# The norm chain of a two-layer diffusion backbone, spread over GpSimd, ScalarE and VectorE

## The diff under test

The multiplication by the root moves from VectorE to GpSimd, for both norms of both layers. Scale and shift stay on ScalarE. The high part moves from ScalarE (`activation` Copy) to VectorE (`tensor_copy`), which makes the low part behind it as before. The buffers `hf` are still two, so GpSimd waits for `h_ready` of the chunk two before (and in the second norm for its router matmul).

```diff
@@ gpsimd
+            def normed(l, which):
+                m, hf, rstd = T if which == 0 or l == 0 else LX, norm_h[which], norm_rstd[which]
+                pool.wait_ge(*after("x_rsqrt", l, which))
+                for k in range(KD):
+                    if which == 1 and k >= 2:
+                        pool.wait_ge(*after("logits", l, k - 2))
+                    if k >= 2:
+                        pool.wait_ge(*after("h_ready", l, which, k - 2))
+                    nc.gpsimd.tensor_tensor(hf[:, k % 2, 0:m], xT[:, k, 0:m], rstd[:, 0:m], ALU.mult).then_inc(*now("x_normed", l, which, k))
...
+                normed(l, 0)
+                normed(l, 1)
                 m2 = 2 * (T if l == 0 else LX)
                 pool.wait_ge(*after("picked", l))
@@ scalar
                         last.then_inc(*now("hf_ready", l, which, k))
-                        act.wait_ge(*after("hf_ready", l, which, k))
-                        f(h[:, k, 0, 0:m], hf[:, k % 2, 0:m], ACT.Copy).then_inc(*now("h_hi", l, which, k))
@@ vector
                 def normed(which):
-                    m, hf, rstd = T if which == 0 else n, norm_h[which], norm_rstd[which]
-                    dve.wait_ge(*after("x_rsqrt", l, which))
-
-                    def rest(k):
+                    m, hf = T if which == 0 else n, norm_h[which]
+                    for k in range(KD):
+                        dve.wait_ge(*after("hf_ready", l, which, k))
+                        nc.vector.tensor_copy(h[:, k, 0, 0:m], hf[:, k % 2, 0:m]).then_inc(*now("h_hi", l, which, k))
                         dve.wait_ge(*after("h_hi", l, which, k))
                         tt(h[:, k, 1, 0:m], hf[:, k % 2, 0:m], h[:, k, 0, 0:m], ALU.subtract).then_inc(*now("h_ready", l, which, k))
-
-                    for k in range(KD):
-                        if which == 1 and k >= 2:
-
-                            dve.wait_ge(*after("logits", l, k - 2))
-                        if k >= 2:
-                            dve.wait_ge(*after("h_ready", l, which, k - 2))
-                        tt(hf[:, k % 2, 0:m], xT[:, k, 0:m], rstd[:, 0:m], ALU.mult).then_inc(*now("x_normed", l, which, k))
-                        if k > 0:
-                            rest(k - 1)
-                    rest(KD - 1)
```

## The program it belongs to

```python
def rms_norm(x, g):
    xf = x.astype(jnp.float32)
    y = xf * lax.rsqrt(jnp.mean(xf * xf, axis=-1, keepdims=True) + EPS)
    return (y * g.astype(jnp.float32)).astype(x.dtype)

def modulate(x, g, shift, scale):
    return rms_norm(x, g) * (1 + scale) + shift

# in each layer, for the latent and the context tokens:
#   h = modulate(x, norm1_g, mod[0], mod[1]);  x = x + mod[2] * token_mixer(h, ...)
#   h = modulate(x, norm2_g, mod[3], mod[4]);  x = x + mod[5] * moe_ffn(h, ...)
```

## Baseline

| | before |
|---|---|
| time, median of 3 | 1850.41 us (1850.29 to 1854.4) |
| the profiled execution | 1850.74 us, span 1848.9 us |
| TensorE busy | 1454.0 us (79%) |
| VectorE busy | 1114.4 us (60%) |
| ScalarE busy | 996.2 us (54%) |
| GpSimd busy | 10.0 us (1%) |
| granted TensorE clock, mean | 0.876 |
| chain that ended last | PE 56%, DVE 17%, ACT 11%, DMA 10%, issue 4% |

### Its profile

How to read it: one execution, slowest core, us unless ns; L and a number is a source line. 1 busy time by engine, 2 the same in 40 slices (tenths; PEclk the granted TensorE clock), 3 DMA queues, 4 the chain that set the end, 5 groups by cost and what they waited for, 6 DMA issues and landing times.

```text
span 1848.9 us, 39348 instructions
## 1 busy us (share of the span) xinstructions
PE 1454.0 (79%) x16889; PEld 1075.1 (58%) x16890; DVE 1114.4 (60%) x1357; ACT 996.2 (54%) x1093; POOL 10.0 (1%) x20
## 2 busy tenths in 40 slices
PE   3576888989999768999998665768879966666764
PEld 1334655544444258999998333446658835666663
DVE  3634665532426375888885256347645657999983
ACT  3744654313323545888784137456435555888871
POOL 1000000000000000000000000000000000000000
PEclk9788799979999978999998766878889986988886
DMA  8321324301323012999993323224533523999980
GB/s 314 120 91 46 138 92 158 138 0 59 123 91 137 0 52 75 363 344 353 348 350 121 138 99 120 92 91 160 193 128 137 183 91 102 394 395 394 394 320 24
DMA packets 148564, 322.27 MB, mean 174 GB/s; under 512 B 4762, under 2 KB 16510, under 8 KB 148464
## 3 DMA queue, kind: packets, MB, share of 16 engines
q1 hardware_dynamic: 147296, 317.20, 47.8%
q0 software_dynamic: 1168, 3.61, 0.6%
HBM read 319.75 MB, written 1.05 MB: 174 GB/s over the span
## 4 chain that ended last, share of the span: by engine, by line
PE 56%; DVE 17%; ACT 11%; DMA 10%; issue 4%; DVEq 1%; SPq 0%; ACTq 0%
PE banks L466 55%; DVE wlo L1450 9%; DMA stage<-in_moe_w_up 9%; ACT whi L1034 5%; ACT arena L1034 4%; DVE arena L1450 4%; DVE arena L1458 1%; ACT L1034 1%; DMA stage<-in_w_mod 1%; ACT h L1034 1%; PE banks L1005 1%; PE banks L634 1%; DVE xT L1458 0%; DVEq L2010 0%; DVEq L2009 0%
## 5 line engine op out<-in xcount | busy, mean ns | idle before, releaser
L1450 DVE TENSOR_TENSOR wlo<-stage,whi 128x2048 bf16<-128x2048 f32 (+2 forms) x276 | 673.8, 2469 | 264.8 <-ACT whi L1034 264.5
L466 PE MATMUL banks<-arena,whi 128*128 128x144 bf16 (+3 forms) x6656 | 587.8, 226 | 113.8 <-DVE wlo L1450 89.7
L1034 ACT ACTIVATE whi<-stage 128x2048 bf16<-128x2048 f32 (+2 forms) x276 | 557.7, 2047 | 48.4 <-DMA stage<-in_moe_w_gate 19.0
L466 PEld LDWEIGHTS banks<-arena,whi 128*128 128x128 bf16 x6656 | 466.2, 103 | 154.1 <-issue 86.4
L466 PE MATMUL banks<-arena,wlo 128*128 128x144 bf16 (+3 forms) x3328 | 547.7, 226 | 1.1 <-issue 1.1
L1034 ACT ACTIVATE arena<-banks 128x512 f32<-128x512 f32 (+4 forms) x355 | 180.9, 534 | 500.8 <-PE banks L466 421.5
L466 PE MATMUL banks<-arena 128*128 128x128 bf16 (+8 forms) x1544 | 269.6, 337 | 95.5 <-DVE arena L1450 34.0
L466 PEld LDWEIGHTS banks<-arena,wlo 128*128 128x128 bf16 x3328 | 330.9, 103 | 19.7 <-issue 3.2
L466 PE MATMUL banks<-h,whi 128*128 128x512 bf16 (+1 forms) x1248 | 298.7, 333 | 35.8 <-DVE h L1450 34.1
L466 PEld LDWEIGHTS banks<-arena 128*128 128x128 bf16 (+4 forms) x1544 | 172.4, 155 | 170.9 <-issue 66.9
L466 PE MATMUL banks<-h,wlo 128*128 128x512 bf16 (+1 forms) x624 | 207.7, 333 | 0.0
(11 more groups left out here) (144 smaller groups left out, 821.8 us busy)
## 6 DMA issues: line engine op xcount, KB each, us to landing
stage<-in_moe_w_gate SPq DMA_DIRECT2D x64, 1024.0 KB, 8.7
stage<-in_moe_w_up SPq DMA_DIRECT2D x64, 1024.0 KB, 7.8
stage<-in_moe_w_down SPq DMA_DIRECT2D x64, 1024.0 KB, 7.8
stage<-in_w_mod SPq DMA_DIRECT2D x24, 2048.0 KB, 9.1
stage<-in_w_in SPq DMA_DIRECT2D x14, 2048.0 KB, 7.9
stage<-in_w_out SPq DMA_DIRECT2D x4, 2048.0 KB, 7.8
stage<-in_w_in SPq DMA_DIRECT2D x6, 1024.0 KB, 6.2
stage<-in_w_pa SPq DMA_DIRECT2D x4, 1024.0 KB, 5.0
```

What stands on the lines that cost most here:

```text
L466: return nc.tensor.matmul(o, a, b, start=start, stop=stop)
L1034: return nc.scalar.activation(o, i, func, **kw)
L1450: return nc.vector.tensor_tensor(o, a, b, op)
```

## Timing with the edit

New time over old: 1.0057, so slower.

| | before | changed |
|---|---|---|
| time, median | 1851.11 us of 6 (1849.88 to 1855.37) | 1862.63 us of 6 (1860.89 to 1864.3) |
| ratio | | 1.0057, 95% interval 1.0044 to 1.007 |
| the profiled execution, span | 1850.74 us, 1848.9 us | 1862.28 us, 1860.4 us |
| GpSimd busy | 10.0 us | 47.4 us |
| granted TensorE clock, mean | 0.876 | 0.868 |

The account below looks back on a forecast made before the run. The prediction took the norm's chain per 128x512 chunk, ScalarE at 1.65 us, as the bound. Losses of 2.4 + 3 + 2, given as 7.5 us and none hidden, led to 1858 us, range 1851 to 1865.

Parts of the forecast that it names:

- its terms of 2.4, 3 and 2: Forecast losses in us: 2.4 for both layers' first norms, 3 for the 512-column second norm, 2 for the half-size norm.
- What bounds the kernel there: In the norms, the chain per 128x512 chunk bounds: ScalarE's two scalings and copy at 1.65 us, VectorE following.
- GpSimd's multiplication, put at 1.2 us: In each 512-column chunk, GpSimd's two-input multiplication was estimated at 1.2 us, from its memset's 0.52 us.
- GpSimd and VectorE taking turns at the full price: In the norms' chunks, strict turns of GpSimd and VectorE would give 2.3 us per chunk; 2.25 was taken.
- The period as a sum of two engines' operations: Chunk period under strict turns: GpSimd's 1.2 us plus VectorE's 1.12 us plus nothing, 2.3 us.
- The first norms, 1.2 us late each: First norm of each layer: two chunks done near 81.6 us, six more at 2.25 end at 95.1 against 93.9.
- The second norm, 3 us late: First layer's second norm: starts from nothing at 629.53, ends at 647.9 us against 644.9, 3 us late.
- The half-size norm, 2 us late: Second layer's second norm, 256 columns: an estimated loss of 2 us.
- None of it hidden: All four norms: the whole 7.5 us reaches the kernel's time, because TensorE waits for the last chunk each time.
- The way to no loss: Norms with undisturbed engines: period 1.9 us, first norms gain 0.7 each, others lose 1.1 and 1.7; 1852 us; same 0.37.

## Looking back

### Why the prediction was right in its range, and where its steps missed

The prediction was 1858 us, slower, with a range of 1851 to 1865; measured were 1862.6 us, 11.5 us (0.6%) slower than before. The main cause: in the 512-column norms the chunk period rose from 1.65 to 2.35 us (about 2.4 in the first layer's second norm), because GpSimd's multiplication and VectorE's work on SBUF take turns while the chunks pass through only two buffers. Together with the half-size norm (1.4 us longer, with nothing on VectorE stretched: there it is mostly the round trip through two buffers and the router matmuls) the four norms became 8.6 us longer. 3.3 us of that were given back in the experts, and 4.5 us were added in the second layer's mixers, where no norm runs, by a lower granted TensorE clock. The smaller terms come to about 2 us: the profiled execution began 1.7 us earlier, the first projections of the first layer took 2.0 us more, also at a lower clock, and the work behind the two second norms came 1.7 us later than their last low parts tell.

That the total lay in the range is in part luck. The forecast loss of 7.5 us (its terms of 2.4, 3 and 2 add up to 7.4) stood against 8.6 in the norms and 11.5 in all, and the largest term outside the norms, 4.5 us by the clock, was not in it.

- What bounds the kernel there (ScalarE at 1.65 us a chunk): right. Afterwards it waited for GpSimd, 1.26 us for each of the last four chunks of a first norm.
- GpSimd's multiplication, put at 1.2 us between one and three of its memset's 0.52 us: right. Two in a row beside an idle VectorE took 2.48 us, 1.24 each. The Trainium skill (GPSIMD Engine Reference, 3.1 Elementwise, with the clock of 1.2 GHz under 1. Specifications) states about 2.6 cycles an element for two inputs; that is an estimate of 1.1 us for 512 columns, the dispatch not counted, and the trace's 1.24 us agree with it.
- GpSimd and VectorE taking turns at the full price, 2.3 us by the sum of their operations, 2.25 taken: right in kind in the first norms, 0.1 short in size, and of small weight in the half-size norm, where no operation of VectorE was stretched and GpSimd's pairs of chunks took 1.6 us in place of 1.4. A cast of 0.43 us took 1.47 and ended 0.28 us behind GpSimd's end. The Trainium skill (SBUF — State Buffer, SBUF: two separate sides) states that the two engines share a port pair as an exclusive lock for a whole instruction, against a VectorE operation in a two-port mode or with two SBUF inputs. The runs agree for the two SBUF inputs: with four buffers subtractions of 0.69 us took 1.64, and with the scaled chunk in PSUM, one SBUF input left, they ran inside GpSimd's multiplication unstretched. The cast has one input and was blocked as well; whether it ran in a two-port mode no row shows.
- The period as a sum of two engines' operations: this step was wrong in its reason. The 2.35 us are a loop: the subtraction frees a buffer, GpSimd starts at once, its 1.26 us block the next chunk's cast, then cast and subtraction follow. With four buffers the turns stayed (subtractions of 1.64 us), but the period was 2.01 us while GpSimd worked and 1.07 when it had finished, and the kernel took 1851.7 us, as before. With the turns taken away from the first norms and the two buffers kept it took 1852.8, and those norms were at 27.39 us, where the changed kernel had 29.21. In the first norms turns and two buffers are both needed for the loss; the half-size norm lost its 1.4 us mostly by the two buffers (with four it was back within 0.1 us, though its subtractions of 0.43 us then took up to 0.91).
- The first norms, 1.2 us late each: measured 1.5 each, as the period was 2.35 and not 2.25. The early start of GpSimd was real: ScalarE scaled its first two chunks at 73.5 us instead of waiting until VectorE's weight split was over.
- The second norm, 3 us late: measured 4.1 by its last low part and 5.2 by the work behind it. GpSimd's third multiplication also waited for the first router matmuls, and the last pair of these took 1.89 us at a granted clock of 0.50 where it took 1.03 at 1.00 before. The half-size norm, 2 us late: measured 1.4, and 2.0 by the work behind it.
- "None of it hidden": wrong. Of the delay at the end of the first layer's second norm 1.7 us were made up by the end of its experts, and 1.6 us behind the second layer's. The latter came back in every kernel with a longer half-size norm (1.5 to 1.6 us); the former differed from one kernel to the next, from 4.8 us given back to nothing.
- Missing altogether: TensorE's clock. In the second layer's mixers, some 90 to 235 us behind its first norm, the same matmuls took 4.8 us more TensorE time, with a mean granted clock of 0.78 and 0.87 against 0.82 and 0.88, and the two stretches were 4.5 us longer. That this hangs on the norm ahead is shown: with the turns taken away in the second layer alone, those stretches were as long as before's (56.8 and 85.3 us); with them taken away in the first layer alone, they were as long as in the changed kernel (57.7 and 88.9). The turns as such do not do it: with four buffers, turns and a norm of 27.4 us the stretches were 56.8 and 85.3 us. By what steps a norm 1.5 us longer shifts the low stretches so far behind it stays open.
- The way to no loss, 1852 us if the two engines do not disturb each other: its chunk period of 1.9 us was met, 1.94, in the first norms with PSUM. Six chunks at 1.9 us would have given each first norm 0.9 us and not 0.7; measured were 0.3 (27.39 against 27.71).

The moves one by one cost no time that can be measured: the high part alone on VectorE 1851.0 us, the multiplication alone on GpSimd 1850.7, where before's runs were at 1851.0, though the norms were 1.9 and 4.2 us longer in sum. Only together do they put the cast where GpSimd's multiplication is running, chunk after chunk.

### What to carry to other kernels

Before work goes to GpSimd, look at what VectorE does in the same period. If it reads two SBUF operands or casts float32 to bf16 out of SBUF, as here, count GpSimd's time as VectorE's, and look for the loop in which one frees the other's buffer: a deeper ring, or an operand in PSUM, breaks it. When a chain in front of a matmul stage gets longer, look at TensorE's granted clock far behind it too; here 4.5 of 11.5 us lay there. And do not add up the stages' losses into a time: between kernels with the same first layer its mixers differed by 2 to 3 us.

### What the runs showed of the hardware

- Blocking goes both ways: a cast of 0.43 us took 1.47 behind GpSimd's start, and four multiplications of 1.24 us took 8.04 us beside VectorE's weight split, which itself grew from 5.83 to 7.86 us.
- Reading from PSUM frees VectorE from it at the price of a slower cast (0.68 against 0.43 us); the subtraction's duration stayed 0.69 us.
- In the second layer's mixers the pattern of the granted clock is not noise: two kernels with the same second layer showed stretches alike within 0.1 us (57.7 and 89.0, 57.7 and 88.9 us) though their first layers differed; the kernel before, the one with four buffers and both with PSUM in the second layer's first norm had 56.8 and 85.3 or 85.4; the two with a single move 58.0 or 58.1 and 84.0 or 83.8.
